# Block two of a two-block transformer kernel: its norm applied where the projections are emptied, and q's transposes further back

## The chip, the cores and the metric

The kernel runs on one core of a Trainium2 chip, as one launch. The metric is the device time of that launch in microseconds. Three runs of the kernel before gave 1977.19, 1979.81 and 1980.0 us.

## What is computed

`x` has 512 tokens of 1024 features, in float32. A first block (retention, differential attention, and a layer of 16384 single-neuron experts, "peer") changes it; then comes block two, the only part that the change touches. Cut to what matters:

```python
def second_block(x, ...):                      # x (1, 512, 1024)
    h = rms_norm(x, norm_g)                    # per token: x * rsqrt(mean(x*x) + eps) * g
    proj = h @ w_in                            # 4 * 128 tokens x D_IN
    q, k, v, qi, ki, wi, z_a, u_b, z_b, gates = split(proj)
    q = rope(rms_norm(q, q_norm_g)); k = rope(rms_norm(k, k_norm_g))
    qi = rope(qi) * 32 ** -0.5; ki = rope(ki); wi = wi * 8 ** -0.5
    # index scores choose min(256, 512 // 4) = 128 keys for each token
    iscore = sum over 8 heads of relu(qi @ ki.T) * wi
    a = attention(q, k, v, over the chosen keys) * silu(z_a)
    b = multiscale_pool(u_b, pool_w) * pool_scale * silu(z_b)
    g = sigmoid(gates + merge_bias)
    y = g[:, 0] * (a @ w_branch_a) + g[:, 1] * (b @ w_branch_b)
    return x + y @ w_out
```

The norm of a token is the product of a gain for each feature, `g`, and of one number for each token, `rsqrt(mean(x*x) + eps)`, here called the token's scale. Ahead of block two's norm stands block one's own final norm, so that the token's scale is that of both (`w.gained[3]`), and the gain is the product of both gains (`w.both_gains`).

## The kernel before

**The programs.** The order of work is written out by hand, one program for each engine: `two_tensor`, `two_scalar`, `two_vector`, `two_pool` and `two_sync` for block two. They meet in semaphores, whose names are in `Signals`. TensorE's program is a stream of products; the other engines feed and empty it. A float32 matrix is split in two parts, "high" and "low" (ScalarE writes the high part at L310, VectorE subtracts for the low one at L321), and each product is a group of three matmuls (L328 to L330), with 512 tokens or columns each.

**From x to h.** `combining` is the end of block one: VectorE adds the last bank to x (L1871). ScalarE squares x by halves (`square`, L2333), VectorE squares it with the gain (`gain`, L2588), sums (`last_mean`, L2597 to L2601), ScalarE takes the root (L401), and VectorE's `last_scale` (L2607) takes the reciprocal and writes, for each token tile, the identity times the scales of its 128 tokens: `spread_two` (L406). `LAST_TILES` does this in three steps: token tile 0, tiles 1 and 2, tile 3. TensorE's `turn` (L2138) multiplies each 128x128 tile of x by this diagonal, so that features come to stand in the partitions and the scale is applied on the way; there are 4 x 8 of these. ScalarE then writes `h_high` (L2355, with the gain), VectorE `h_low` (L2629), eight each, and the products begin.

**The projections.** They come in the order kv, index (qi, ki, wi), u_b, z_b, z_a, q, gates. kv, index, z_a and q are token-major, tokens in the partitions; u_b, z_b and the gates are feature-major, with the tokens along the row. When a projection's last chunk of weights is through, its four banks are emptied by ScalarE at L2364 (`gather`, with Silu for z_b and z_a), which adds to the semaphore `made`; the table `MADE` says what count each name begins at. The gates' 16 tiles are moved with `gate_moved`, and ScalarE takes their sigmoids in `open_gates` (L2483).

**What stands between.** `between` puts pieces of other work between the banks of a projection, by planned costs in us (`index_cost`, `choose_costs`, `norm_costs`). All engines walk through the same list, so that their orders agree. The pieces are the index scores (`scoring`: TensorE L2201, ScalarE relu L2422 and weighing L2427, then VectorE L2712 for token tile 1 and POOL L2103 for tiles 2 and 3, both of them sums over heads), the choice of keys on VectorE (L2731, L2734: maximum and replace), and then the attention, which begins with `prepare`: norm and rotation of q on VectorE (L2682 is the last), then q's 16 transposes on TensorE (L2169). `prepare` on TensorE yields 5.5, the planned us of products that pass before these transposes. POOL also makes the trailing means of u_b (L2111 to L2122).

**A row of scales** for feature-major work is made in block one at the program's start: POOL writes the scales to DRAM and reads them back, the same row in all partitions (`row_by_dram`, L1393).

## Time and profile before

| what | us |
|---|---|
| median of 3 runs | 1979.81 |
| the profiled execution, its own time | 1979.66 |
| its span in the profile | 1978.4 |
| TensorE busy with matmuls | 1955.4 (99%) |
| VectorE busy | 1214.7 (61%) |
| ScalarE busy | 722.4 (37%) |
| POOL busy | 876.3 (44%) |

The page has one execution; its times are in us from the span's start. PE is TensorE, DVE is VectorE, ACT is ScalarE. Matmuls overlap in their pipeline, so a matmul of 0.39 us is followed by the next 0.23 us after its start. In a timeline, a row gives the start, the busy time, the engine, the line, what is written and what is read, how many instructions are taken together, and in brackets how long the engine was idle before it and what ended that. Block two begins at 1616.8 us with its transposes.

### The profile page before, as it was taken

What the parts mean: (1) busy time and instruction counts of PE and PEld (TensorE: products, weight loads), DVE (VectorE), ACT (ScalarE), POOL (GpSimd) and SP (SyncE); (2) the same over time, 40 slices, a digit from 0 to 9 for tenths busy, and PEclk for the clock granted to TensorE, in tenths of its full rate; (3) what the DMA queues carried; (4) which work ended last, traced back from release to release, by engine and by line L of the source; (5) the groups of instructions that cost most, each with busy time, mean ns of one, the idle gap of its engine ahead of it and who ended that gap; (6) DMA issues with size and microseconds to landing.
All of it is one profiled execution on the core that took longest, in us unless ns stands there. A gap on an engine that the chain in (4) does not pass through costs nothing.

```text
span 1978.4 us, 23744 instructions
## 1 busy us (share of the span) xinstructions
PE 1955.4 (99%) x9127; PEld 1586.3 (80%) x9127; DVE 1214.7 (61%) x2185; ACT 722.4 (37%) x1044; POOL 876.3 (44%) x597
## 2 busy tenths in 40 slices
PE   8999999999999999999999999999999999999999
PEld 7777888888888766888888878888888888777787
DVE  4364442499999675222223588888888874795344
ACT  3335432332333344222223333333333334635452
POOL 1000000006878888887700677877787600720000
PEclk9999999999999999999999999999999999999999
DMA  7543333146666667866657799999999923232122
GB/s 252 170 138 118 128 108 127 43 146 146 146 146 144 137 120 205 238 149 146 144 187 249 254 376 355 368 382 358 353 378 354 390 74 96 86 88 62 44 95 85
DMA packets 178704, 375.18 MB, mean 190 GB/s; under 512 B 56928, under 2 KB 92256, under 8 KB 169120
## 3 DMA queue, kind: packets, MB, share of 16 engines
q1 hardware_dynamic: 109264, 277.03, 40.9%
q0 software_dynamic: 64112, 84.38, 16.4%
q10 hardware_dynamic: 5216, 12.26, 1.7%
q8 instruction: 72, 1.18, 0.3%
q14 instruction: 40, 0.33, 0.1%
HBM read 312.64 MB, written 60.95 MB: 189 GB/s over the span
## 4 chain that ended last, share of the span: by engine, by line
PE 93%; DVE 3%; issue 1%; ACT 1%; DMA 1%; ACTq 0%; SPq 0%; DVEq 0%
PE bank L1573 35%; PE bank L328 17%; PE bank L330 17%; PE bank L329 17%; PE bank L1453 1%; PE bank L2252 1%; PE bank L1189 1%; PE bank L2232 1%; PE bank L550 1%; PE bank L2241 1%; DVE x L1839 0%; PE bank L570 0%; DVE mix L930 0%; PE bank L418 0%; DVE v_low L1828 0%
## 5 line engine op out<-in xcount | busy, mean ns | idle before, releaser
L1427 POOL DMA_INDIRECT gates_scratch<-slot_gate,slot_place x256 | 440.9, 1722 | 300.1 <-DVE slot_place L1384 205.6
L1573 PE MATMUL bank<-xn_low,u_high 128*128 128x512 f32 x1024 | 409.8, 400 | 0.0
L1573 PE MATMUL bank<-xn_high,u_high 128*128 128x512 f32 x1024 | 399.5, 390 | 0.0
L1573 PE MATMUL bank<-xn_high,u_low 128*128 128x512 f32 x1024 | 398.1, 389 | 0.0
L1624 DVE TENSOR_TENSOR u_low<-u_raw,u_high 128x1024 fp32r<-128x1024 f32 x128 | 156.4, 1223 | 265.1 <-ACT u_high L1595 250.2
L328 PE MATMUL bank<-v_high,w_high 128*128 128x512 f32 x768 | 299.1, 389 | 1.4 <-DVE v_low L1828 1.4
L329 PE MATMUL bank<-v_low,w_high 128*128 128x512 f32 x768 | 298.8, 389 | 0.0
L330 PE MATMUL bank<-v_high,w_low 128*128 128x512 f32 x768 | 298.8, 389 | 0.0
L321 DVE TENSOR_TENSOR weights_low<-weights_raw,weights_high 128x1024 fp32r<-128x1024 f32 (+1 forms) x105 | 127.6, 1217 | 220.3 <-ACT weights_high L310 220.3
L1719 POOL DMA_INDIRECT row_unit<-units_scratch,slot_place x128 | 171.8, 1342 | 145.9 <-DMA units_scratch<-hidden 107.2
L1712 POOL DMA_INDIRECT row<-in_peer_v,row_places x128 | 192.8, 1506 | 81.6 <-DVE x L1839 48.1
L1573 PEld LDWEIGHTS bank<-xn_high,u_high 128*128 128x128 f32 x1024 | 192.1, 188 | 40.3
L1573 PEld LDWEIGHTS bank<-xn_low,u_high 128*128 128x128 f32 x1024 | 194.1, 190 | 34.8
L1573 PEld LDWEIGHTS bank<-xn_high,u_low 128*128 128x128 f32 x1024 | 192.2, 188 | 35.0
L1611 ACT ACTIVATE hidden<-bank 128x512 f32<-128x512 f32 x128 | 76.5, 598 | 383.1 <-PE bank L1573 303.0
L1775 ACT ACTIVATE v_high<-v_raw 128x2048 fp32r<-128x2048 f32 x64 | 122.7, 1918 | 206.5 <-PE bank L330 173.5
L310 ACT ACTIVATE weights_high<-weights_raw 128x1024 fp32r<-128x1024 f32 (+1 forms) x105 | 109.2, 1041 | 189.4 <-PE bank L330 178.4
L1828 DVE TENSOR_TENSOR v_low<-v_raw,v_high 128x2048 fp32r<-128x2048 f32 x64 | 146.5, 2288 | 47.6 <-ACT v_high L1775 41.1
L328 PEld LDWEIGHTS bank<-v_high,w_high 128*128 128x128 f32 x768 | 144.2, 188 | 32.1 <-DVE v_low L1828 2.5
L1839 DVE SCALAR_TENSOR_TENSOR x<-row,row_weight,x 128x1024 f32<-128x1024 f32 x128 | 164.1, 1282 | 7.4 <-DVE row_weight L1835 0.4
L330 PEld LDWEIGHTS bank<-v_high,w_low 128*128 128x128 f32 x768 | 144.2, 188 | 30.1
L329 PEld LDWEIGHTS bank<-v_low,w_high 128*128 128x128 f32 x768 | 144.2, 188 | 29.8
(339 smaller groups left out, 3043.5 us busy)
## 6 DMA issues: line engine op xcount, KB each, us to landing
u_raw<-in_peer_u SPq DMA_DIRECT2D x128, 512.0 KB
v_raw<-in_peer_v SPq DMA_DIRECT2D x64, 1024.0 KB
weights_raw<-in_w_in SPq DMA_DIRECT2D x62, 512.0 KB
hidden_scratch<-hidden SPq DMA_DIRECT2D x128, 192.0 KB
hidden_in<-hidden_scratch SPq DMA_DIRECT2D x32, 768.0 KB
gates_scratch<-nothing POOLq DMA_DIRECT2D x32, 512.0 KB, 2.9
gate_in<-gates_scratch SPq DMA_DIRECT2D x32, 512.0 KB
weights_raw<-in_w_out SPq DMA_DIRECT2D x16, 512.0 KB
```

The lines of the kernel that those rows point to most:

```text
L321: dve.engine.tensor_tensor(st.part(st.low[n % st.PAIRS], n), st.part(st.raw[n % st.RAW], n), st.part(st.high[n % st.PAIRS], n).bitcast(F32 ...
L328: engine.matmul(out, lh, rh, start=first, stop=False)
L329: engine.matmul(out, lh, rl, start=False, stop=False)
L330: return engine.matmul(out, ll, rh, start=False, stop=last)
L1427: pool.engine.indirect_dma_start(gates, bass.IndirectOffsetOnAxis(p.slot_place[t][:, i:i + 1], 0), p.slot_gate[t][:, i:i + 1], None, compu ...
L1573: step = pe.engine.matmul(m.bank[b][:, :], left[:, k, :], right[:, k, :], start=(done == 0), stop=(done == 3 * KT - 1))
L1624: dve.engine.tensor_tensor(p.u_low[j % U_PAIRS][:, :, :], p.u_raw[j % U_RAW][:, :, :], p.u_high[j % U_PAIRS][:, :, :].bitcast(F32), ALU.su ...
L1712: pool.engine.indirect_dma_start(p.row[i % ROWS][:, :], None, values, bass.IndirectOffsetOnAxis(p.row_places[:, i:i + 1], 0)).then_inc(s.r ...
L1719: pool.engine.indirect_dma_start(p.unit[:, i:i + 1], None, units, bass.IndirectOffsetOnAxis(p.slot_place[DENSE][:, i:i + 1], 0)).then_inc( ...
L1775: act.engine.activation(p.v_pair[n % 2][0][:, :, :], p.v_raw[n % 2][:, :, :], ACT.Copy).then_inc(s.v_high, 1)
L1828: v.tensor_tensor(low[:, :, :], p.v_raw[n % 2][:, :, :], high[:, :, :].bitcast(F32), ALU.subtract).then_inc(s.v_low, 1)
L1839: v.scalar_tensor_tensor(out=keep.x[:, 0, :], in0=p.row[i % ROWS][:, :], scalar=p.row_weight[:, i:i + 1], in1=keep.x[:, 0, :], op0=ALU.mul ...
```

## The change

It touches block two alone.

1. The transposes of x are plain: `transpose` against the identity in place of a product with `spread_two`. They wait for the additions to x and no longer for the scales. `spread_two` is gone; `last_scale` is one reciprocal, which adds to `norm_scale`.
2. h is now x times the gain, without the scale of a token. ScalarE's eight `h_high` stand ahead of the last square and the last root, VectorE's eight `h_low` ahead of the last `gain`, mean and scale.
3. The scale is applied where banks are emptied: for kv, index, z_a and q by ScalarE's `scale=w.gained[3][:, i:i + 1]` in the same instruction, and for ki and wi in VectorE's `move_keys`. u_b and z_b are emptied by VectorE, times `scale_row` (signal `row_scaled`, table `SCALED`); z_b's Silu is then ScalarE's, in place (`open_scaled`, L2384 of the changed kernel). u_b has no ScalarE instruction any more.
4. POOL writes the scales to DRAM and reads them back as a row at its start in block two, and multiplies the 16 gate tiles by it behind the means of u_b (`gate_scaled`); ScalarE's sigmoids wait for all 16.
5. TensorE's `prepare` yields 5.5 + `LATER`, which is 5.0.

```diff
-SPARE = 1.2
-MADE = {"kv": 0, "index": 4, "u_b": 8, "z_b": 12, "z_a": 16, "q": 20}
+SPARE, LATER = 1.2, 5.0
+MADE = {"kv": 0, "index": 4, "z_b": 8, "z_a": 12, "q": 16}
+SCALED = {"u_b": 0, "z_b": 4}
+LAST_SCALES = 3 + len(LAST_TILES)
...
 def two_pool(m, w):
     pool, s = m.pool, m.s
+    pool.wait_ge(s.norm_scale, LAST_SCALES)
+    row_by_dram(m, 1, w.gained[3], w.scale_row)
...
-    pool.wait_ge(s.made, MADE["u_b"] + 4)
+    pool.wait_ge(s.row_scaled, SCALED["u_b"] + 4)
...
+    pool.wait_ge(s.scale_row_ready, 32)
+    for half in range(2):
+        for branch in range(2):
+            for i in range(4):
+                part = w.gate[half][branch][:, i, :]
+                pool.wait_ge(s.gate_moved, 8 * half + 4 * branch + i + 1)
+                pool.engine.tensor_tensor(part, part, w.scale_row[:, :], ALU.mult).then_inc(s.gate_scaled, 1)
...
     def turn(t, columns):
-        pe.wait_ge(s.scales_spread, TT + t + 1)
+        for half in range(2):
+            pe.wait_ge(*outputs_added(m, half, t))
...
-            step = pe.engine.matmul(m.bank[b][:, t * P:t * P + P], keep.x[:, t, k * P:k * P + P], w.spread[:, t, :],
-                                    start=True, stop=True)
+            step = pe.engine.transpose(m.bank[b][:, t * P:t * P + P], keep.x[:, t, k * P:k * P + P], ident)
...
     def prepare():
         yield from norm_costs(A_HEADS)
-        yield 5.5
+        yield 5.5 + LATER
...
+    act.wait_ge(s.gains_ready, 2)
+    for k in range(KT):
+        act.wait_ge(s.turned, 3 * KT + k + 1)
+        act.engine.activation(w.h_high[:, k, :], m.bank[TURN_BANKS[k]][:, :], ACT.Copy, scale=w.both_gains[:, k:k + 1]).then_inc(s.turned_high, 1)
     square(3, 1)
     for _ in combining:
         pass
     root(2)
-    act.wait_ge(s.gains_ready, 2)
-    for k in range(KT):
-        act.wait_ge(s.turned, 3 * KT + k + 1)
-        act.engine.activation(w.h_high[:, k, :], m.bank[TURN_BANKS[k]][:, :], ACT.Copy, scale=w.both_gains[:, k:k + 1]).then_inc(s.turned_high, 1)
...
-            act.engine.activation(tensor[:, i, :], bank[:, 0:width], func).then_inc(s.made, 1)
+            act.engine.activation(tensor[:, i, :], bank[:, 0:width], func, scale=w.gained[3][:, i:i + 1]).then_inc(s.made, 1)
...
+    def open_scaled(i):
+        act.wait_ge(s.row_scaled, SCALED["z_b"] + i + 1)
+        act.engine.activation(w.mixed[:, i, :], w.mixed[:, i, :], ACT.Silu).then_inc(s.made, 1)
...
-    gather("u_b", w.pooled, between(spare, choosing, choosing, choosing))
+    project_scalar(m, "u_b", between(spare, choosing, choosing, choosing))
...
-    gather("z_b", w.mixed, between(spare, choosing), ACT.Silu)
+    project_scalar(m, "z_b", between(spare, choosing), open_scaled)
...
-        act.wait_ge(s.gate_moved, 16)
+        act.wait_ge(s.gate_scaled, 16)
...
-        dve.step(v.reciprocal(w.gained[3][:, tiles], w.gained[2][:, tiles]))
-        dve.settle()
-        spread_scales(m, keep, w.spread, w.gained[3], range(tiles.start, tiles.stop))
+        v.reciprocal(w.gained[3][:, tiles], w.gained[2][:, tiles]).then_inc(s.norm_scale, 1)
...
-    gain(2 * TT - 1)
-    last_mean(2)
-    last_scale(2)
     for k in range(KT):
         dve.wait_ge(s.turned_high, 3 * KT + k + 1)
         v.scalar_tensor_tensor(out=w.h_low[:, k, :], in0=m.bank[TURN_BANKS[k]][:, :], scalar=w.both_gains[:, k:k + 1],
                                in1=w.h_high[:, k, :].bitcast(F32), op0=ALU.mult, op1=ALU.subtract).then_inc(s.turned_low, 1)
+    gain(2 * TT - 1)
+    last_mean(2)
+    last_scale(2)
...
+    def scale_row(name, tensor):
+        def take(i):
+            dve.wait_ge(s.scale_row_ready, 32)
+            dve.wait_ge(s.multiplied, m.stream.summed(name, i))
+            v.tensor_tensor(tensor[:, i, :], m.bank[BANKS_OF.get(name, range(4))[i]][:, :], w.scale_row[:, :], ALU.mult).then_inc(s.row_scaled, 1)
+        return take
...
-    project_vector(m, "u_b", between(spare, choosing, choosing, choosing))
-    project_vector(m, "z_b", between(spare, choosing))
+    project_vector(m, "u_b", between(spare, choosing, choosing, choosing), scale_row("u_b", w.pooled))
+    project_vector(m, "z_b", between(spare, choosing), scale_row("z_b", w.mixed))
```

**Order on VectorE where block one ends**, before; `squares` and `junk_two` belong to `gain`, the `norm_small` rows to the mean and the scale:

```order
L2588 ISA junk_two,norm_small<-squares_230,gain_square 128x512 [waits last_squared]
L2588 ISA norm_small 128x1
L2588 ISA junk_two,norm_small<-squares_231,gain_square 128x512 [waits gained_squared,last_squared]
L2588 ISA norm_small 128x1
L2597 TENSOR_TENSOR norm_small<-norm_small 128x1 [waits gained_squared]
L2597 TENSOR_TENSOR norm_small<-norm_small 128x1
L2599 TENSOR_SCALAR norm_small<-norm_small 128x1 [waits vector_step]
L2601 SCALAR_TENSOR_TENSOR norm_small<-norm_small 128x1 [waits vector_step]
L2607 RECIPROCAL norm_small<-norm_small 128x1 [waits norm_root]
L406 TENSOR_SCALAR spread_two<-ident,norm_small 128x128 [waits vector_step]
L2629 SCALAR_TENSOR_TENSOR h_low<-bank,both_gains,h_high 128x512 [waits turned_high] x8
L393 TENSOR_SCALAR norm_small<-norm_small 128x4
```

The same place in the changed kernel:

```order
L2626 RECIPROCAL norm_small<-norm_small 128x2 [waits norm_root]
L2607 ISA junk_two,norm_small<-squares_230,gain_square 128x512 [waits last_squared]
L2607 ISA norm_small 128x1
L2643 SCALAR_TENSOR_TENSOR h_low<-bank,both_gains,h_high 128x512 [waits turned_high] x8
L2607 ISA junk_two,norm_small<-squares_231,gain_square 128x512 [waits gained_squared,last_squared]
L2607 ISA norm_small 128x1
L2616 TENSOR_TENSOR norm_small<-norm_small 128x1 [waits gained_squared]
L2616 TENSOR_TENSOR norm_small<-norm_small 128x1
L2618 TENSOR_SCALAR norm_small<-norm_small 128x1 [waits vector_step]
L2620 SCALAR_TENSOR_TENSOR norm_small<-norm_small 128x1 [waits vector_step]
L2626 RECIPROCAL norm_small<-norm_small 128x1 [waits norm_root]
```

The split into `h_low` has moved ahead of the last half of the gained sums and of the last reciprocal, and no `spread_two` is written. ScalarE's row has its eight `h_high` ahead of the last square and root in the same way.

**Order on ScalarE at z_b's last chunk**, before; `relu` at L2422 empties a bank of index scores, L2427 weighs it:

```order
L310 ACTIVATE weights_high_63<-weights_raw_60 128x1024 [waits multiplied,weights_arrived1]
L2364 ACTIVATE z_b<-bank 128x512 [waits multiplied] x2
L2422 ACTIVATE relu_185<-bank 128x512 [waits index_summed,index_scored]
L2427 ACTIVATE relu_185<-relu_185,ki_wi 128x512 [waits index_relu]
L2364 ACTIVATE z_b<-bank 128x512 [waits multiplied]
L2422 ACTIVATE relu_184<-bank 128x512 [waits index_summed,index_scored]
```

The same place in the changed kernel, with the silus at L2384, relus at L2441 and their weighing at L2446:

```order
L310 ACTIVATE weights_high_63<-weights_raw_60 128x1024 [waits multiplied,weights_arrived1]
L2384 ACTIVATE z_b<-z_b 128x512 [waits row_scaled] x2
L2441 ACTIVATE relu_185<-bank 128x512 [waits index_summed,index_scored]
L2446 ACTIVATE relu_185<-relu_185,ki_wi 128x512 [waits index_relu]
L2384 ACTIVATE z_b<-z_b 128x512 [waits row_scaled]
L2441 ACTIVATE relu_184<-bank 128x512 [waits index_summed,index_scored]
```

The row is the same, but the silus now wait for `row_scaled`, which is VectorE's. There the two first evictions (L2667) stand behind VectorE's half of the weight split (L321):

```order
L2760 MATCH_REPLACE index_total_186<-index_top,index_total_187 128x256 [waits vector_step]
L321 TENSOR_TENSOR weights_low_66<-weights_raw_60,weights_high_63 128x1024 [waits weights_high]
L2667 TENSOR_TENSOR z_b<-bank,scale_row_two 128x512 [waits multiplied] x2
L2757 MAX index_top<-index_total_186 128x8 [waits vector_step]
L2760 MATCH_REPLACE index_total_187<-index_top,index_total_186 128x256 [waits vector_step]
L2667 TENSOR_TENSOR z_b<-bank,scale_row_two 128x512 [waits multiplied]
```

The evictions come into a row that had maximum and replace (L2757, L2760) only.

**Order on TensorE at q's first transposes**, before:

```order
L330 MATMUL bank<-h_high,weights_low_67 128x512
L2169 MATMUL bank<-ident,q 128x128 [waits mixed,rotated]
L2169 MATMUL bank<-ident,q 128x128 x3
L328 MATMUL bank<-h_high,weights_high_62 128x512 [waits gate_moved,weights_low]
L329 MATMUL bank<-h_low,weights_high_62 128x512
L330 MATMUL bank<-h_high,weights_low_65 128x512
L328 MATMUL bank<-h_high,weights_high_62 128x512
```

The same place in the changed kernel; it is the first chunk's last groups, then the transposes, then the second chunk:

```order
L328 MATMUL bank<-h_high,weights_high_62 128x512 [waits gate_moved]
L329 MATMUL bank<-h_low,weights_high_62 128x512
L330 MATMUL bank<-h_high,weights_low_65 128x512
L328 MATMUL bank<-h_high,weights_high_62 128x512
L329 MATMUL bank<-h_low,weights_high_62 128x512
L330 MATMUL bank<-h_high,weights_low_65 128x512
L2183 MATMUL bank<-ident,q 128x128 [waits mixed,rotated]
L2183 MATMUL bank<-ident,q 128x128 x3
L328 MATMUL bank<-h_high,weights_high_63 128x512 [waits weights_low]
L329 MATMUL bank<-h_low,weights_high_63 128x512
L330 MATMUL bank<-h_high,weights_low_66 128x512
```

Eight groups of three products that stood behind the four transposes stand ahead of them now, and the transposes are followed by a product that waits for the next pair of weights. On ScalarE and VectorE the rows of this place are unchanged.

## Rows read from the trace of the kernel before

**Rows 1.** The page: TensorE's busy tenths in 40 slices, and the chain that ended last.
```profile
PE   8999999999999999999999999999999999999999
...
PE 93%; DVE 3%; issue 1%; ACT 1%; DMA 1%; ACTq 0%; SPq 0%; DVEq 0%
```

**Rows 2.** Timeline of TensorE at the start of block two: start, us busy, instruction.
```profile
1616.83 1.50 PE L2138 MATMUL bank<-spread_two,x 128*128 128x128 f32 x12
1619.48 6.07 PE L2138 MATMUL bank<-spread_two,x 128*128 128x128 f32 x52 [1.15 <-DVE spread_two L406]
1625.71 0.35 PE L328 MATMUL bank<-weights_high,h_high 128*128 128x256 f32 x1 [0.15 <-DVE h_low L2629]
```

**Rows 3.** Busy us by window: PE, PEld, DVE, ACT, POOL, then clock, DMA, GB/s.
```profile
1670.00:1684.00 14.00, 11.62 (x64) 7.87 (x63) 6.13 (x13) 9.21 (x18) 1.01 (x1) 1.00 0.13 37
1783.80:1867.30 83.50, 82.09 (x480) 64.24 (x480) 36.89 (x97) 45.91 (x117) 0.00 (x0) 1.00 0.17 51
```

**Rows 4.** Timeline of TensorE, index scores of token tiles 1 (first), 2 and 3.
```profile
1674.96 0.71 PE L2201 MATMUL bank<-index_k,index_q 32*128 32x256 f32 x8 [1.33 <-ACT relu L2422]
...
1679.68 0.93 PE L2201 MATMUL bank<-index_k,index_q 32*128 32x384 f32 x8 [1.05 <-ACT relu L2422]
...
1687.60 0.93 PE L2201 MATMUL bank<-index_k,index_q 32*128 32x384 f32 x8
...
1703.58 1.14 PE L2201 MATMUL bank<-index_k,index_q 32*128 32x512 f32 x8
```

**Rows 5.** Timeline of TensorE, three groups of transposes against the identity.
```profile
8.07 5.45 PE L526 MATMUL bank<-ident,x 128*128 128x128 f32 x24 [1.30 <-DMA x<-in_x]
...
1774.96 0.60 PE L2169 MATMUL bank<-ident,q 128*128 128x128 f32 x4
...
1897.09 1.91 PE L2293 MATMUL bank<-ident,q 128*128 128x128 f32 x16
```

**Rows 6.** Timelines of VectorE and ScalarE at the start of block two.
```profile
1618.35 0.68 DVE L1871 TENSOR_TENSOR x<-x,bank 128x512 f32<-128x512 f32 x1
...
1624.81 5.36 DVE L2629 SCALAR_TENSOR_TENSOR h_low<-bank,both_gains,h_high 128x512 fp32r<-128x512 f32 x8 [2.33 <-ACT h_high L2355]
...
1624.09 4.73 ACT L2355 ACTIVATE h_high<-bank,both_gains 128x512 fp32r<-128x512 f32 x8 [2.13 <-PE bank L2138]
```

**Rows 7.** DMA issues of the first 60 us: count, KB each, us to landing.
```profile
scale_row<-scale_rows_scratch POOLq DMA_DIRECT2D x1, 256.0 KB, 6.4
...
scale_rows_scratch<-mix_small POOLq DMA_DIRECT2D x1, 2.0 KB, 10.6
```

**Rows 8.** Timeline of VectorE at the index sums and at z_b's last chunk.
```profile
1679.57 0.48 DVE L2712 SCALAR_TENSOR_TENSOR bias<-relu,ki_wi,bias 128x256 f32<-128x256 f32 x1 [0.28 <-ACT relu L2422]
...
1701.81 1.53 DVE L321 TENSOR_TENSOR weights_low<-weights_raw,weights_high 128x1024 fp32r<-128x1024 f32 x1 [2.74 <-ACT weights_high L310]
```

**Rows 9.** Timeline of ScalarE at the same places.
```profile
1672.07 0.66 ACT L2422 ACTIVATE relu<-bank 128x256 f32<-128x256 f32 x2
...
1680.59 0.49 ACT L2422 ACTIVATE relu<-bank 128x384 f32<-128x384 f32 x1 [1.06 <-PE bank L2201]
...
1686.43 0.49 ACT L2422 ACTIVATE relu<-bank 128x384 f32<-128x384 f32 x1 [0.17 <-POOL bias L2103]
...
1701.68 1.24 ACT L2364 ACTIVATE z_b<-bank 128x512 f32<-128x512 f32 x2
1702.82 0.59 ACT L2422 ACTIVATE relu<-bank 128x512 f32<-128x512 f32 x1
```

**Rows 10.** VectorE by line, 1684 to 1714: busy, mean ns, then idle before.
```profile
L321 DVE TENSOR_TENSOR weights_low<-weights_raw,weights_high 128x1024 fp32r<-128x1024 f32 x6 | 7.9, 1324 | 11.3 <-ACT weights_high L310 11.3
```

**Rows 11.** Timeline of VectorE at the end of q's rotation and in the attention.
```profile
1773.03 0.42 DVE L2682 TENSOR_TENSOR q<-rotary_work 128x256 f32<-128x256 f32 x1
...
1784.04 1.22 DVE L321 TENSOR_TENSOR weights_low<-weights_raw,weights_high 128x1024 fp32r<-128x1024 f32 x1 [1.16 <-ACT weights_high L310]
```

**Rows 12.** POOL by line and form, 1680 to 1745: count, busy, mean ns, idle.
```profile
L2115 POOL TENSOR_TENSOR summing<-summing 128x512 f32<-128x512 f32 x10 | 12.5, 1248 | 0.8
```

More of the change, by code:

```diff
@@ L82, in __init__ @@
     def __init__(self, nc):
-        self.tensor_step, self.scalar_step, self.vector_step, self.pool_step = semaphores(
-            nc, "tensor_step scalar_step vector_step pool_step")
+        self.scalar_step, self.vector_step, self.pool_step, self.gate_scaled = semaphores(
+            nc, "scalar_step vector_step pool_step gate_scaled")
         self.tables_arrived, self.lambda_arrived, self.subln_arrived, self.alibi_arrived, self.decay_arrived = semaphores(
@@ L137, in __init__ @@
             nc, "tables_two_arrived rotary_arrived rotary_reduced rotary_ready gains_ready last_squared gained_squared")
-        (self.made, self.kiw_moved, self.heads_squared, self.rotated, self.keys_twice, self.index_four, self.two_turned, self.two_moved, self.index_weight) = semaphores(
-            nc, "made kiw_moved heads_squared rotated keys_twice index_four "
+        (self.made, self.row_scaled, self.kiw_moved, self.heads_squared, self.rotated, self.keys_twice, self.index_four, self.two_turned, self.two_moved, self.index_weight) = semaphores(
+            nc, "made row_scaled kiw_moved heads_squared rotated keys_twice index_four "
                 "two_turned two_moved index_weight")
@@ L206, in __init__ @@
         self.s = s = Signals(nc)
-        self.pe = Lane(nc.tensor, s.tensor_step)
+        self.pe = Lane(nc.tensor, None)
         self.act = Lane(nc.scalar, s.scalar_step)
@@ L1949, in __init__ @@
         self.keys = rows.tensor("keys", [P, KV_HEADS, T], F32)
-        rows.at += KV_HEADS * T * 4
+        self.scale_row = rows.tensor("scale_row_two", [P, T], F32)
+        rows.at += T * 4
         self.q = rows.tensor("q", [P, TT, T], F32)
@@ L1974, in __init__ @@
         early = Region(nc, p.scores_at)
-        self.spread = early.tensor("spread_two", [P, TT, P], F32)
+        early.at += TT * P * 4
         self.squares = [early.tensor(f"squares{i}", [P, BANK], F32) for i in range(4)]
@@ L2156, in freed @@
         def freed(i):
+            if name in SCALED:
+                return s.row_scaled, SCALED[name] + i + 1
             return (s.kiw_moved, i + 1) if name == "index" else (s.made, MADE[name] + i + 1)
@@ L2363, in make @@
             bank = m.bank[BANKS_OF.get(name, range(4))[i]]
-            act.engine.activation(tensor[:, i, :], bank[:, 0:width], func).then_inc(s.made, 1)
+            act.engine.activation(tensor[:, i, :], bank[:, 0:width], func, scale=w.gained[3][:, i:i + 1]).then_inc(s.made, 1)
         project_scalar(m, name, pieces, make)
+    def open_scaled(i):
+        act.wait_ge(s.row_scaled, SCALED["z_b"] + i + 1)
+        act.engine.activation(w.mixed[:, i, :], w.mixed[:, i, :], ACT.Silu).then_inc(s.made, 1)
+    act.wait_ge(s.norm_scale, LAST_SCALES)
     gather("kv", w.kv, None)
@@ L2641, in move_keys @@
         dve.wait_ge(s.made, MADE["index"] + i + 1)
-        v.tensor_copy(w.kiw[:, i, :], m.bank[BANKS_OF["index"][i]][:, QUERIES:QUERIES + COLUMNS]).then_inc(s.kiw_moved, 1)
+        dve.wait_ge(s.norm_scale, LAST_SCALES)
+        v.tensor_scalar(w.kiw[:, i, :], m.bank[BANKS_OF["index"][i]][:, QUERIES:QUERIES + COLUMNS], w.gained[3][:, i:i + 1], None,
+                        ALU.mult).then_inc(s.kiw_moved, 1)
+    def scale_row(name, tensor):
[4 more added lines that the diff above has]
+        return take
     scaling = residual()
```

## The prediction

> **What bounds the kernel.** The page says it at once: TensorE is busy in all 40 slices, and the chain that ended last is almost wholly its matmuls [rows 1]. So time moves only where TensorE waits, or where its own list of instructions gets shorter. Everything the change touches lies behind 1609 us, so I looked for TensorE's idle time there, stretch by stretch. Three places have some. At 1618.3 us, between block one's last products and block two's first, TensorE sends 12 records of block two's transposes, waits 1.15 us for a `spread_two` tile of VectorE, sends 52 more, and starts its first product at 1625.71 [rows 2]. From 1670 to 1684 it is busy for 11.62 of 14.00 us [rows 3], and both waits there are for ScalarE's relus: 1.33 and 1.05 us [rows 4]. In block two's attention it is busy for 82.09 of 83.50 us [rows 3]; the granted clock is 1.00 in both stretches. Other engines' waits cost nothing here.
>
> **The lead-in.** Before, each of the 32 transposes is a float32 product with a scaled diagonal and leaves two records; 52 of them take 6.07 us, the last one's own 0.27 included, so 0.114 us each, and 64 make 7.3 us. After, they are transposes against the identity, one record each, like q's: 4 in 0.60 and 16 in 1.91 us, 0.11 us each [rows 5]. So 32 make 3.5 us: 3.8 us fewer. The wait of 1.15 us goes too, since nothing of the norm is ahead of them any more. What is late next: x and the banks. The last addition to x starts at 1618.35 and takes 0.68 us [rows 6]; without the spread tile in front of it it is some 0.2 us earlier and lands at 1618.8. TensorE has sent 18 transposes by then (1616.83 + 18 x 0.11 = 1618.8) and needs it just there, so 0 to 0.2 us are lost. The first transpose of the last token tile is then done at 1616.8 + 25 x 0.11 + 0.27 = 1619.9, ScalarE's `h_high` follows, VectorE's `h_low` 0.72 us behind it, and the first product 0.90 us behind that (1624.09, 1624.81, 1625.71 before [rows 2, 6]): 1621.5. That is **4.2 us** earlier; TensorE now waits about 1.1 us for this chain where it waited 0.15. ScalarE and VectorE are free by then, because the last square, the last gained sum and their root stand behind the split, where the products of `kv` cover them.
>
> **The row of scales** is written to DRAM and read back on POOL's queue. The same pair at the program's start needed 10.6 and 6.4 us to land [rows 7], 17.0 together. The scales are ready near 1628, the first use is VectorE's first `u_b` bank near 1668: cost nothing, covered by 20 us of products.
>
> **u_b.** ScalarE loses four evictions, VectorE gets them, at 0.68 us each (a bank addition's time [rows 6]), some 0.6 from one to the next. Before, ScalarE's relus stood behind an eviction that waited for TensorE's own product, and TensorE's next scores for those relus. Now nothing is in between: four relus take 1.3 us (two in 0.66 [rows 9]) and end before TensorE is back, which has 0.7 us of scores [rows 4] and two groups of three products, 1.4 us, to send first. The waits of 1.33 and 1.05 go: **2.4 us**. Something comes back. The relus of token tile 2 wait for the last of eight index sums on VectorE, which ended at 1679.57 + 0.48 = 1680.05 [rows 8]; with four evictions in its row but no waits for ScalarE it ends near 1679.2 (1672.4 + 0.2 + 8 x 0.5 + 4 x 0.6). From the relu at 1680.59 to the end of the one at 1686.43 go 6.3 us [rows 9], a table load among them, so the fourth relu ends at 1685.6, while TensorE's next scores come at 1687.60 - 2.4 = 1685.2 [rows 4]: **0.5 us** back, or none to 1.0.
>
> **z_b** is where I expect a new wait. ScalarE's row is weight split, two silus, relu; TensorE's last scores wait for that relu. Before: silus at 1701.68, right behind the split, relu at 1702.82 [rows 9], scores at 1703.58 [rows 4], just in time. Now the silus read what VectorE has scaled, and VectorE does its own half of the weight split first: 1701.81 + 1.53 = 1703.34 [rows 8], two evictions to 1704.6, second silu to 1705.1, relu to 1705.7. TensorE, which is at this place as before relative to both, waits **2.1 us**; if VectorE's split takes its usual 1.22 us, 1.8. VectorE itself has room: its six weight splits between 1684 and 1714 waited 11.3 us for ScalarE [rows 10], and four evictions are 2.4.
>
> **q's transposes.** LATER puts them behind 8 more groups of three products, 8 x 0.68 = 5.4 us: from 1774.96 [rows 5] to 1780.4. Their input was ready at 1773.03 + 0.42 = 1773.5 [rows 11], so nothing waited and nothing is won. ScalarE keeps its row and now stands longer before the first move, with a weight split behind it; that split ends near 1782.7, VectorE's near 1784, and the products that need it come at 1787. The attention ends some 4 us later among the products, with 38 groups still behind it. Cost: nothing.
>
> **Gates.** POOL multiplies 16 gate tiles, 1.25 us each [rows 12], on an engine that was idle. The last comes about 1.3 us behind the last gate's move, and ScalarE's sigmoids start some 0.4 us later; the weight split behind them has 5 us of room. Beside the attention eight of them can slow VectorE: its split took 1.53 us with POOL at work, 1.22 without [rows 8, 11]. I take **0.3 us**, between 0 and 1.5. A rule of the Trainium skill says more (SBUF — State Buffer, "SBUF: two separate sides"): a VectorE operation with two SBUF inputs and a reading GpSimd operation exclude each other for a whole instruction; by it each meeting would cost up to 1.25 us and the sum above could be some 1 us smaller. The 0.3 us more in the row speak for less.
>
> **Sum:** 4.2 + 2.4 - 0.5 - 2.1 - 0.3 = 3.7 us. The profiled execution took 1979.66 us (span 1978.4), its neighbours' median is 1979.81, so both say the same: 1979.7 - 3.7 = **1976.0 us**, 0.19% less. A measurement here tells about 0.2% (4.0 us, so 1975.7) from no change.
>
> **Rivals.**
> A. The z_b wait doesn't come: the relu finds ScalarE free, or VectorE's split is earlier. For: the same path had room in the scores before. Against: the orders on both engines. Gain 5.8 us, 1973.9. Chance 0.15.
> B. The transposes run at the rate of the program's first ones, 24 in 5.45 us, 0.22 each [rows 5]. Then they end at 1616.8 + 32 x 0.22 = 1623.9, the last tile's first at 1622.7, the first product starts at 1624.3: 1.4 us instead of 4.2, sum 0.9, 1978.8. Against: 32 later ones, right between products, ran at 0.11, and the granted clock is 1.00 wherever I looked [rows 3]. The Trainium skill (TensorE: Matmul & The Clock Gate, "Part 4: PE-mode transpose") says that transposes don't count as work for the clock's monitor. By that rule this rival is the forecast. Chance 0.08.
> C. The index chain and POOL cost more than I took: a second wait at the scores of tile 2 or 3, or VectorE's scores late in the attention. 2 us more are lost: 1978.0. Chance 0.17.
> D. Slower: VectorE's lateness reaches q's rotation. It works without a pause from 1713 to 1777, so what it is late at the start stays. If none of its eight evictions were absorbed, the rotation would end at 1773.5 - 4.2 + 4.8 = 1774.1, with TensorE there at 1780.4 - 3.7 = 1776.7. It decides from 2.6 us of further delay, and the kernel is slower from 6.3 us; at 8 us it takes 1981.4. Against: 11.3 us of idle splits [rows 10]. Chance 0.08.
>
> **How the numbers follow.** The forecast has 0.52, its own range is 1974.8 to 1977.5. A quarter to a half of it lies below 1975.7. With A that makes 0.42 for faster, 0.50 for no change (the rest of it, B, C), 0.08 for slower. Range 1973.4 to 1979.1: from A to B.
>
> **What would show it.** Right: 32 records of transposes in 3.5 us, no wait for `spread_two`, first product at 1621.5; no wait for a relu near 1670; one of about 2 us before the last scores near 1700, with ScalarE's two silus just before the relu; no wait at q. Wrong: transposes at 0.22 us; scores that never wait; TensorE waiting for `weights_low` or `rotated`.

## The result: 4 us slower, and the profile after

The changed kernel takes 1983.65 us (median of 16 runs, 1981.59 to 1986.71), the kernel before 1979.7 (median of 16, most of them beside it). The ratio is 1.0026, 95% interval 1.0018 to 1.0033: 3.6 to 6.5 us slower. The forecast was 1976.0 with a range of 1973.4 to 1979.1. The profiled execution is the slowest of the 16, 1986.71 us with a span of 1985.4. That is 7.0 us more than the span before, and 2.25 us of them lie ahead of block two, where nothing was changed (block two starts at 1619.08 in place of 1616.83, and between 1614.4 and 1617.7 in the runs below). So stretches of block two are compared here, not its absolute times.

TensorE's timeline and waits in the changed kernel, at the start of block two and at the index scores:

```profile
1619.08 3.66 PE L2151 MATMUL bank<-ident,x 128*128 128x128 f32 x32
1623.68 0.36 PE L328 MATMUL bank<-weights_high,h_high 128*128 128x256 f32 x1 [0.95 <-DVE h_low L2643]
...
1675.12 0.93 PE L2215 MATMUL bank<-index_k,index_q 32*128 32x384 f32 x8
...
1683.43 0.93 PE L2215 MATMUL bank<-index_k,index_q 32*128 32x384 f32 x8 [0.37 <-ACT relu L2441]
...
1701.70 1.60 PE L2215 MATMUL bank<-index_k,index_q 32*128 32x512 f32 x8 [2.18 <-ACT relu L2441]
```

Against [rows 2]: 32 records in 3.66 us, no `spread_two`, and 4.60 us from the first transpose to the first product where it was 8.88. Against [rows 4]: the two waits near 1675 and 1680 are gone, a small one has come at token tile 2's second scores and one of 2.18 us ahead of the last scores.

Further on in TensorE's timeline, q's transposes and the worst place of the attention:

```profile
1780.11 0.60 PE L2183 MATMUL bank<-ident,q 128*128 128x128 f32 x4
...
1800.57 0.49 PE L2246 MATMUL bank<-keys,q_turned 64*128 64x128 f32 x4
...
1803.50 0.47 PE L328 MATMUL bank<-h_high,weights_high 128*128 128x512 f32 x1 [2.17 <-ACT gate_two L2528]
```

Behind these scores, VectorE's and ScalarE's timelines (L2788 is VectorE's score step, L2470 ScalarE's exponential, L2528 the move of a gate's bank):

```profile
1801.10 0.29 DVE L2788 CUSTOM_DVE_ANT_0 weights<-bank,bias 128x128 f32<-128x128 f32 x1 [4.64 <-PE bank L2246]
...
1801.43 0.40 ACT L2470 ACTIVATE weights<-weights,small_two 128x128 f32<-128x128 f32 x1 [2.03 <-DVE small_two L2788]
...
1801.83 1.04 ACT L310 ACTIVATE weights_high<-weights_raw 128x1024 fp32r<-128x1024 f32 x1
1802.78 0.57 ACT L2528 ACTIVATE gate_two<-bank 128x512 f32<-128x512 f32 x1
```

VectorE had waited 4.64 us for the scores and ScalarE 2.03 us for VectorE; ScalarE's weight split and its move of a gate's bank stand behind that exponential, and TensorE's next product waits for this bank.

All waits of TensorE in the attention, 1787 to 1879 (waited for, us in total, times, longest), and before, 1783 to 1868:

```profile
PE bank L2255 <- ACT turned L2478: 3.2, 9, 1.0
PE bank L328 <- ACT gate_two L2528: 2.2, 1, 2.2
PE bank L2246 <- DVE small_two L2788: 1.5, 2, 1.1
```

```profile
PE bank L2241 <- ACT turned L2459: 1.3, 2, 1.0
```

And TensorE by window in the changed kernel (busy us, then the granted clock):

```profile
1700.00:1704.00 4.00, 2.30 (x10) 0.78 0.47 135
1704.00:1708.00 4.00, 4.00 (x16) 0.79 0.00 0
...
1804.00:1808.00 4.00, 4.00 (x17) 0.58 0.45 131
```

Behind both waits of over 2 us the granted clock fell below 1.00, between these two places it is 1.00. The ledger of block two, from TensorE's marks in the two timelines:

| stretch of TensorE | before | after | difference | forecast |
|---|---|---|---|---|
| first transpose to first product | 8.88 | 4.60 | -4.28 | -4.2 |
| first index scores to token tile 2's first | 8.34 | 5.81 | -2.53 | -2.4 |
| to token tile 3's first scores | 15.80 | 16.24 | +0.44 | +0.5 |
| to the last scores | 8.10 | 10.34 | +2.24 | +2.1 |
| to the mixing products (clock 0.78) | 48.80 | 50.39 | +1.59 | 0 |
| mixing products to the transposes of `a` (L2293, after L2307) | 144.71 | 151.99 | +7.28 | +0.3 |

The rest is equal to 0.01 us. Together the rows make 4.74 us, and the first four are within 0.15 us of the forecast. All of the miss is in the last two.

### The profile page after: what moved, and what is told of

Read it like the earlier page. It is cut to its first block, busy times and chain, and to the rows that moved or that the text cites. A ratio compares the mean times of both kernels' runs of the same rounds, so it can differ in the third digit from the quotient of the medians.

```text
span 1985.4 us, 23702 instructions
## 1 busy us (share of the span) xinstructions
PE 1956.6 (99%) x9095; PEld 1585.1 (80%) x9095; DVE 1222.4 (62%) x2189; ACT 721.9 (36%) x1040; POOL 901.5 (45%) x615
## 4 chain that ended last, share of the span: by engine, by line
PE 92%; DVE 4%; ACT 2%; issue 2%; DMA 0%; POOL 0%; ACTq 0%; DVEq 0%
PE bank L1573 35%; PE bank L328 17%; PE bank L330 17%; PE bank L329 17%; PE bank L1453 1%; PE bank L1189 1%; PE bank L550 1%; DVE v_low L1828 1%; PE bank L2266 1%; PE bank L2246 1%; DVE x L1839 1%; PE bank L570 0%; PE bank L2255 0%; DVE mix L930 0%; DMA x<-in_x 0%
## 5 line engine op out<-in xcount | busy, mean ns | idle before, releaser
L321 DVE TENSOR_TENSOR weights_low<-weights_raw,weights_high 128x1024 fp32r<-128x1024 f32 (+1 forms) x105 | 127.8, 1219 | 213.6 <-ACT weights_high L310 211.3
L1719 POOL DMA_INDIRECT row_unit<-units_scratch,slot_place x128 | 176.2, 1377 | 145.4 <-DMA units_scratch<-hidden 106.7
L1712 POOL DMA_INDIRECT row<-in_peer_v,row_places x128 | 188.7, 1474 | 82.4 <-DVE x L1839 48.9
```

The costliest lines, as they stand in the source:

```text
L321: dve.engine.tensor_tensor(st.part(st.low[n % st.PAIRS], n), st.part(st.raw[n % st.RAW], n), st.part(st.high[n % st.PAIRS], n).bitcast(F32 ...
L1712: pool.engine.indirect_dma_start(p.row[i % ROWS][:, :], None, values, bass.IndirectOffsetOnAxis(p.row_places[:, i:i + 1], 0)).then_inc(s.r ...
L1719: pool.engine.indirect_dma_start(p.unit[:, i:i + 1], None, units, bass.IndirectOffsetOnAxis(p.slot_place[DENSE][:, i:i + 1], 0)).then_inc( ...
```

## The experiments

Each was timed in three or five rounds against the kernel before (1979.3 to 1979.6 in those groups). The changed kernel's median, 1983.65 us, is from its own group of runs; the ratios, all against the kernel before, tie the groups together. Each trace is one execution, and where it lies far from the median, the text says so. "Kernel 5" is the kernel of experiment 5.

**1. LATER back to 0.**

```diff
-SPARE, LATER = 1.2, 5.0
+SPARE, LATER = 1.2, 0.0
```

> The changed kernel with LATER = 0. Theory M (misaligned rows): the 7.3 us lost between the mixing products and the transposes of a come from TensorE's attention standing 8 product groups behind ScalarE's row, so that a gate bank's move on ScalarE stands behind exponentials that wait for TensorE. Then these waits go, but TensorE meets q's rotation, which was ready at 1778.2 while it would arrive at 1774.7: one wait of about 3.5 us for `rotated` and a clock that falls behind it (1.5 us); total about 1982, 1.5 to 2 us faster than the changed kernel. Rival L (load): POOL's gate products slow the attention by themselves; then the loss of 7 us stays and the wait of 3.5 us comes on top: about 1988.

1982.79 us (ratio 1.0017, 1.0007 to 1.0026; the trace is of the fastest execution, 1980.78). The attention's waits for a gate move and for VectorE are gone, and TensorE waits at q instead:

```profile
1774.32 0.48 PE L2183 MATMUL bank<-ident,q 128*128 128x128 f32 x1 [3.39 <-DVE q L2708]
```

Behind this wait the granted clock is 0.77 and 0.80 in two windows of 4 us. So the 5.0 cover a rotation that is late, and cost about what they save. That q's rotation is late is the changed kernel's own doing:

**2. LATER 0, and POOL's gate products held until the rotation is done.**

```diff
     pool.wait_ge(s.scale_row_ready, 32)
+    pool.wait_ge(s.rotated, 4)
     for half in range(2):
```

> The changed kernel with LATER = 0, and POOL's gate products held until q's rotation is done (it waits for `rotated` 4 before the first). Theory P (shared path): four of VectorE's rotary products took 1.47 us in place of 0.42 because POOL's four gate products ran beside them. Then they take 0.42 again, `rotated` is ready 4.2 us earlier, TensorE doesn't wait at q, and the kernel takes about 1977, 2.5 us less than before the change. Rival: the rotation is late for another reason (VectorE's evictions of u_b and z_b); then the 1.4 us products or the wait at q stay and it takes 1980 to 1982.

1976.73 us (0.9986, 0.9977 to 0.9995), 6 us less than experiment 1. In the traces the stretch from the mixing products to the transposes of `a` takes 144.84 us in place of 149.96: the wait of 3.39 is gone, and the other 1.7 go with the fall of the clock behind it. The cause stands in VectorE's and POOL's timelines. In the changed kernel:

```profile
1771.66 1.47 DVE L2705 TENSOR_TENSOR rotary_work<-q,cosine 128x256 f32<-128x256 f32 x1
1773.05 2.93 DVE L2705 TENSOR_TENSOR rotary_work<-q,sine 128x256 f32<-128x256 f32 x2
1775.91 1.51 DVE L2705 TENSOR_TENSOR rotary_work<-q,cosine 128x256 f32<-128x256 f32 x1
1777.45 0.42 DVE L2707 TENSOR_TENSOR q<-rotary_work 128x256 f32<-128x256 f32 x1
...
1771.55 5.58 POOL L2135 TENSOR_TENSOR gate_two<-gate_two,scale_row_two 128x512 f32<-128x512 f32 x4 [26.75 <-ACT gate_two L2528]
```

With the products held (the rotary products are at L2706 there, POOL's at L2136):

```profile
1768.68 0.43 DVE L2706 TENSOR_TENSOR rotary_work<-q,cosine 128x256 f32<-128x256 f32 x1
1769.02 0.76 DVE L2706 TENSOR_TENSOR rotary_work<-q,sine 128x256 f32<-128x256 f32 x2
1769.69 0.42 DVE L2706 TENSOR_TENSOR rotary_work<-q,cosine 128x256 f32<-128x256 f32 x1
...
1770.82 1.22 DVE L321 TENSOR_TENSOR weights_low<-weights_raw,weights_high 128x1024 fp32r<-128x1024 f32 x1
1771.96 0.69 DVE L2758 MAX8 index_top<-index_total 128x8 f32<-128x512 f32 x1
...
1774.52 2.26 DVE L321 TENSOR_TENSOR weights_low<-weights_raw,weights_high 128x1024 fp32r<-128x1024 f32 x1 [1.08 <-ACT weights_high L310]
...
1771.14 6.80 POOL L2136 TENSOR_TENSOR gate_two<-gate_two,scale_row_two 128x512 f32<-128x512 f32 x4 [29.31 <-DVE q L2709]
```

Four rotary products of 0.42 us took 1.47 to 1.51 beside POOL's, 4.2 us in all; once POOL stays away they take 0.42. The held products then meet two weight splits and a maximum. The split at 1770.82 began ahead of POOL's first product and keeps its 1.22 us, while that product takes 2.05 in place of 1.27; the one at 1774.52 takes 2.26; the maximum stays at 0.69. Both slowed kinds read two SBUF tiles. The Trainium skill has this as a rule (SBUF — State Buffer, "SBUF: two separate sides"): such a VectorE operation and a GpSimd operation that reads SBUF exclude each other, and the one that starts first keeps the shared ports for its whole length. With that rule, the trace agrees: each rotary product is 1.05 us longer, most of a product of POOL, and at 1770.82 it is POOL that pays.

**3. The kernel before, with the 5.0 alone.**

```diff
         yield from norm_costs(A_HEADS)
-        yield 5.5
+        yield 10.5
```

> The kernel before, with only the 5.0 added to what TensorE's prepare yields. Theory M: it alone brings waits for ScalarE's gate moves and turned weights in the attention and costs 5 to 7 us: 1985 to 1987. Rival L: without POOL's gate products the attention has room, the delay costs nothing: 1979.7.

1986.7 us (1.0039, 1.0025 to 1.0054). Mixing products to transposes of `a` take 151.85 us, the changed kernel's 151.99, and the wait is at the same place:

```profile
1803.56 0.47 PE L328 MATMUL bank<-h_high,weights_high 128*128 128x512 f32 x1 [2.17 <-ACT gate_two L2509]
```

Against the kernel before, the delay alone adds 7.14 us to this stretch, of the changed kernel's 7.28. So these us are the delay's, and POOL's products beside the attention add nothing that the trace shows.

**4. z_b's silus two banks later in ScalarE's row.**

```diff
-    project_scalar(m, "z_b", between(spare, choosing), open_scaled)
+    project_scalar(m, "z_b", between(spare, choosing), lambda i: open_scaled(i - 2) if i > 1 else None)
+    open_scaled(2)
+    open_scaled(3)
```

> The changed kernel with z_b's four silus two banks later in ScalarE's row, so that the relu stands ahead of them. Theory Z: the wait of 2.18 us ahead of the last index scores goes, and with it the fall of the granted clock to 0.78 and 0.79 over the next 8 us (1.6 us of the ledger): 3.5 to 3.9 us faster than the changed kernel, about 1980. Rival: the clock falls there for another reason, then only 2.2 us: 1981.5. Rival 2: the relu then waits for POOL's sums and nothing is won: 1983.7.

1980.66 us (1.0009, 0.9999 to 1.0018), 3.0 less than the changed kernel by the medians, between the theory's 3.5 to 3.9 and the rival's 2.2. In the two traces the first transpose to the mixing products takes 3.87 us less, the wait and the clock's fall both. The forecast chain is in the changed kernel's timelines, VectorE and ScalarE:

```profile
1697.68 1.52 DVE L321 TENSOR_TENSOR weights_low<-weights_raw,weights_high 128x1024 fp32r<-128x1024 f32 x1 [2.74 <-ACT weights_high L310]
1699.13 1.28 DVE L2667 TENSOR_TENSOR z_b<-bank,scale_row_two 128x512 f32<-128x512 f32 x2
...
1699.84 1.23 ACT L2384 ACTIVATE z_b<-z_b 128x512 f32<-128x512 f32 x2 [2.19 <-DVE z_b L2667]
1700.97 0.58 ACT L2441 ACTIVATE relu<-bank 128x512 f32<-128x512 f32 x1
```

ScalarE waits 2.19 us for VectorE, which does its weight split first, and the relu stands behind the silus. With the silus later the scores come without a wait:

```profile
1697.42 0.71 PE L2215 MATMUL bank<-index_k,index_q 32*128 32x512 f32 x4
```

**5. Experiments 2 and 4 together** (no new line).

> LATER = 0, gate products held until q's rotation is done, and z_b's silus two banks later, together. Theories M, P and Z add up: from the 1976.7 us of the held kernel the wait of 2.18 us goes and some of the clock's fall behind it: 1973.5 to 1974.5, a gain of about 0.3% over the kernel before. Rival: the last index scores are then early for POOL's sums or for VectorE's choice of keys and a wait comes back: 1976.

1972.11 us (six runs, 1971.79 to 1973.63), ratio 0.9966, 0.9953 to 0.9978: faster than both kernels, and 1.4 us below what was expected. Its granted clock is 1.00 over the whole span. In its trace block two is 6.3 us shorter than before; the other 1.3 of 7.6 us lie ahead of it, where nothing was changed.

**6. The 5.0 on all three engines**, in the changed kernel: `yield 5.5 + LATER` in ScalarE's and VectorE's `prepare` too.

> The changed kernel with LATER = 5.0 added on ScalarE's and VectorE's prepare too, so that the three rows are shifted together. Theory M (misaligned rows): the waits in the attention go, the rotation is still covered: about 1976.5, 7 us faster than the changed kernel. Rival N (the attention is simply too late, and its waits come from its own chain with less work beside it): the 7 us stay, 1983, or waits move behind the gates' products: 1980.

1983.98 us (1.002, 1.0011 to 1.0029): the theory of mere misalignment fell. The trace is of the fastest execution, 1980.41 us. In it the waits changed their kind and hardly their sum; 1782 to 1872:

```profile
PE bank L2246 <- DVE small_two L2788: 5.9, 3, 2.3
PE bank L2255 <- ACT turned L2478: 0.5, 2, 0.3
```

The longest, 2.35 us, in VectorE's and TensorE's timelines:

```profile
1813.06 1.22 DVE L321 TENSOR_TENSOR weights_low<-weights_raw,weights_high 128x1024 fp32r<-128x1024 f32 x1 [1.88 <-ACT weights_high L310]
1814.20 0.68 DVE L2853 TENSOR_TENSOR b_low<-z_b,b_high 128x512 fp32r<-128x512 f32 x1
1814.80 0.42 DVE L2788 CUSTOM_DVE_ANT_0 weights<-bank,bias 128x256 f32<-128x256 f32 x1
...
1815.37 0.70 PE L2246 MATMUL bank<-keys,q_turned 64*128 64x256 f32 x4 [2.35 <-DVE small_two L2788]
```

VectorE's score step stands in its row behind a weight split that waits 1.88 us for ScalarE, and TensorE's next scores wait for it.

**7. POOL's 16 gate products left out**, LATER 0: the gates go into the sigmoids without the tokens' scales.

> LATER = 0 and POOL's 16 gate products left out (the gates then lack the tokens' scales; sigmoids follow the moves). Theory P: the rotary products take 0.42 us, no wait at q, and the time is that of the held kernel, 1976.7, since the other products and the holding cost nothing. Rival: products beside the attention or ahead of the sigmoids cost something too: then 1 to 2 us less, 1975.

1976.25 us (0.9982, 0.9973 to 0.9991), 0.5 below experiment 2, within the scatter of both. The rotary products take 0.42 us. Once they don't meet the rotation, the gate products cost some 0.5 us at most, which these runs don't tell from nothing.

**8. LATER = 2.5.**

> The changed kernel with LATER = 2.5, four product groups (2.7 us) in place of eight. The wait at q falls from 3.39 to some 0.7 us. Theory M: the wait of 2.17 us for a gate move comes from a shift of 5.4 us, so 2.7 us are within its slack of 3.3 and the attention runs nearly as before: 1979 to 1980. Rival: any shift blocks ScalarE's row, the loss is proportional: 1982.

1981.35 us (1.0009, 1.0 to 1.0018; the trace, 1979.41 us, has the clock at 1.00 throughout block two). The wait at q is 0.71 as expected, and the 2.17 us for the gate's bank are gone, as the theory had it. But the changed kernel's other waits all stay, 3.2 us for turned weights and 1.5 for VectorE: 4.7 us where some 1.3 were expected. By the median the rival was nearer.

**9. ScalarE waits for u_b's banks again**, in kernel 5, without emptying them.

```diff
-    project_scalar(m, "u_b", between(spare, choosing, choosing, choosing))
+    project_scalar(m, "u_b", between(spare, choosing, choosing, choosing), lambda i: act.wait_ge(s.multiplied, m.stream.summed("u_b", i)))
```

> The fastest kernel so far (LATER 0, gate products held, silus late; 1972.1 us), and ScalarE again waits for each of u_b's banks, as it did before the change, without emptying them. Theory U: the two waits of TensorE for a relu (1.33 and 1.05 us before the change) came from relus that stood in ScalarE's row behind a wait for a product; without the eviction's 0.6 us some 0.7 and 0.45 us of them come back: 1973.2. Rival: they came from the evictions' own time; then nothing comes back: 1972.1.

1974.01 us, 1.9 more than kernel 5 and 0.8 more than expected (in the traces, 1.1 more from the first to the last index scores). The waits are back, at 0.84 and 0.56 us:

```profile
1668.66 0.71 PE L2216 MATMUL bank<-index_k,index_q 32*128 32x256 f32 x8 [0.84 <-ACT relu L2442]
...
1672.90 0.93 PE L2216 MATMUL bank<-index_k,index_q 32*128 32x384 f32 x8 [0.56 <-ACT relu L2442]
```

The relu's place behind a wait for a product made most of them; the rest of 1.33 and 1.05, 0.49 us each, fits the eviction's own time, which is left out here.

**10. Each transpose of x done twice**, in kernel 5.

```diff
-            step = pe.engine.transpose(m.bank[b][:, t * P:t * P + P], keep.x[:, t, k * P:k * P + P], ident)
+            pe.engine.transpose(m.bank[b][:, t * P:t * P + P], keep.x[:, t, k * P:k * P + P], ident)
+            step = pe.engine.transpose(m.bank[b][:, t * P:t * P + P], keep.x[:, t, k * P:k * P + P], ident)
```

> The fastest kernel so far with each transpose of x done twice (64 in place of 32). Theory T: the transposes lie wholly on the path at 0.114 us each, and the h chain hangs on the last tile's: 32 more cost 3.6 us, 1975.7. Rival: the wait of 0.95 us behind them for h_low takes some of it up: 2.7 us, 1974.8.

1975.99 us, 3.9 more by the medians; in the traces (this one is of the fastest execution, 1974.3 us), first transpose to first product takes 7.34 us in place of 4.61, 2.73 more, and the wait of 0.95 is gone. The trace is with the rival: the last tile's own transposes now cover part of the h chain. The medians are nearer to the first; with a scatter of some 1 us in each they don't decide it.

**11. The kernel before with the 5.0 on all three engines.**

> The kernel before with 5.0 added to prepare on TensorE, ScalarE and VectorE alike, no gate products on POOL. Theory S: the waits for VectorE's score step with shifted rows (1.94, 2.35 and 1.57 us) come from the row itself, where that step stands behind a weight split that waits for ScalarE, and the attention is 5 us later among fewer gate groups: then they are here too, 1984 to 1985. Rival C: they came from VectorE being slowed by POOL's products: then they are gone and it takes 1980.

1984.69 us (1.0032, 1.002 to 1.0045). The waits for the score step are here without any product of POOL (1.48, 2.35 and 1.56 us). So they come from the rows.

**12. LATER = -1.2 in kernel 5.**

> The fastest kernel so far with LATER = -1.2: TensorE takes q's transposes two product groups earlier (1.4 us). q's rotation is ready 1.7 us ahead of them now, so no wait there; the attention's one wait of 1.00 us is for a turned weight and moves with the rows. Expected: no difference, 1972.1 within 1 us. If the attention's place were a lever in both directions, 1 us less.

1986.71 us (1.0036, 1.0022 to 1.005): 14.6 us more for two product groups, far outside what was expected. The waits from 1776 to 1878, and one of them in ScalarE's and TensorE's timelines:

```profile
PE bank L2256 <- ACT turned L2479: 10.7, 15, 1.3
PE bank L2247 <- DVE small_two L2791: 1.5, 2, 1.1
```

```profile
1847.94 0.60 ACT L2531 ACTIVATE gate_two<-bank 128x512 f32<-128x512 f32 x1 [2.61 <-PE bank L330]
1848.44 0.59 ACT L2479 ACTIVATE turned<-bank 128x512 f32<-128x512 f32 x1
...
1849.17 0.63 PE L2256 MATMUL bank<-ident,weights 128*128 128x128 f32 x4 [1.27 <-ACT turned L2479]
```

ScalarE has the move of a gate's bank ahead of the turned weights, and this move waits for a product of TensorE, whose products of the gates now stand two groups further back. So ScalarE waits for TensorE, and then TensorE for ScalarE. Eight of the fifteen waits are of this kind, 8.9 of the 10.7 us. The granted clock stays at 1.00.

**13. -1.2 on all three engines, in kernel 5.**

> The fastest kernel with -1.2 added to prepare on all three engines, not on TensorE alone. Theory M (rows must match): the 12 us of waits in the attention that -1.2 on TensorE alone brought go, only the wait for q's rotation (0.93 us) stays: 1973 to 1974. Rival S (the place of the attention among the groups is what costs): they stay, 1980 to 1986.

1979.32 us (1.0001, 0.9991 to 1.0011), where 1973 to 1974 was expected with matching rows and 1980 or more without an effect of theirs. Matching rows took 12.2 us of attention waits down to 5.6. The trace is of the slowest of ten executions, 1983.12 us, at a mean granted clock of 0.996 where the others have 0.997 to 0.999. At the last of its waits, 2.25 us at 1862.54, TensorE's windows show the clock at its lower level, 1.2 of 2.4 GHz:

```profile
1860.00:1864.00 4.00, 1.75 (x9) 0.70 0.38 131
1864.00:1868.00 4.00, 4.00 (x16) 0.50 0.00 0
1868.00:1872.00 4.00, 4.00 (x14) 0.52 0.00 0
1872.00:1876.00 4.00, 4.00 (x19) 1.00 0.00 0
```

**14. LATER = 1.2 in kernel 5.**

> The fastest kernel with LATER = 1.2, on TensorE alone: q's transposes two product groups later. Theory M: the rows no longer match, some waits for ScalarE's turned weights come, 2 to 4 us: 1974 to 1976. Rival: a small shift later is within the slack of ScalarE's row: 1972.1.

1980.14 us (1.0006, 0.9996 to 1.0016), 8 more than kernel 5: 5.6 us of waits, and a clock of 0.76, 0.50 and 0.89 in three windows of 4 us behind the longest, 1.55 us. Neither guess was near.

TensorE's waits in the attention, in us (summed from each timeline, without the one for q), and the median time, side by side. In kernel 5 POOL's gate products are held; in the changed kernel they are not, and with no delay (experiment 1) its attention has 1.5 us of waits all the same:

| added to prepare | TensorE alone | all three engines |
|---|---|---|
| -1.2 (kernel 5) | 12.2, 1986.7 us | 5.6, 1979.3 us |
| 0 (kernel 5) | 1.4, 1972.1 us | the same kernel |
| 1.2 (kernel 5) | 5.6, 1980.1 us | not tried |
| 2.5 (changed kernel) | 4.7, 1981.4 us | not tried |
| 5.0 (changed kernel) | 6.9, 1983.7 us | 6.3, 1984.0 us |
| 5.0 (kernel before) | 6.6, 1986.7 us | 5.6, 1984.7 us |

## Why the prediction was wrong

**The lead-in** held: 4.28 us against 4.2, transposes in 3.66 against 3.5, the new wait 0.95 against 1.1. The rate of the later rows of [rows 5] was the right one, the granted clock over the transposes is 1.00, and rival B fell; the rule on transposes that spoke for it does not show here.

**u_b** held: both relu waits gone (2.53 against 2.4) and a wait of 0.37 back at token tile 2's second scores, for the reason given. Experiment 9 shows the mechanism.

**z_b** held in its wait, 2.18 against 2.1, by the chain given. What the sum lacked is the clock behind it: 1.59 us in this trace. Experiments 1, 7 and 8 have the same wait of 2.18 and no fall (48.8 us to the mixing products), experiments 2 and 6 have it (50.4). It is a risk, not a fixed price: the executions of experiment 7, one and the same program, run from 1973.9 us at a mean granted clock of 1.00 to 1978.1 at 0.998.

**q's transposes** is the step that failed: "Cost: nothing" was 7.28 us. Waits of TensorE in the attention are 5.6 of them (6.9 against 1.3); the other 1.7 are, by estimate, the slowed clock behind the wait of 2.17, as behind z_b's. The "nothing" was argued from the input's readiness and from the number of groups left. Neither is what holds the attention together. Its 32 steps pass TensorE, VectorE, ScalarE and TensorE again, and between two of them each engine has other pieces in a fixed row. At 1800.57 TensorE sends scores; ScalarE's exponential for them is ahead of a weight split and of the move of a gate's bank; TensorE's next product wants that bank and waits 2.17 us, and the granted clock is 0.58 in the window behind it. Experiment 3 shows that the delay does this alone, experiments 6 and 11 that shifting all rows together doesn't mend it, experiments 12 and 13 that 1.2 us less breaks it, on TensorE alone or on all three, and experiment 14 that 1.2 more on TensorE does. So 5.5 is a place at which these rows fit, and every other value tried brought 4.7 to 12.2 us of waits against 1.4. Shown is that both the match of the rows (12.2 against 5.6 us of waits at -1.2) and the place among the groups count; at 5.0 matching the rows changes the kind of the waits and hardly their sum. The traces name the piece for the longest waits: the gate's bank at 5.0 on TensorE alone, VectorE's score step behind a weight split at 5.0 on all three, the turned weights behind a gate's move at -1.2. For the shorter waits, and at 1.2 and 2.5, it stays open.

**The gates** were mis-sized by the wrong row. From 1.53 against 1.22 us for a weight split [rows 8, 11] I took 0.3 us for all, and discounted the rule of the two SBUF inputs. The first four products met the most exposed work, the rotation, at 1.05 us each: 4.2 us on VectorE. In the changed kernel the 5.0 hid this (`q` ready at 1778.2, TensorE there at 1780.1); experiment 1 shows it at 3.39 us of TensorE. So the two steps belong together: the delay covers the gate products' damage and costs as much (1983.65 us with it, 1982.79 without).

**The rivals.** D had q's rotation late, but from eight evictions on VectorE and 8 us of delay; those were absorbed. Its time, 1981.4, is nearer to the result than the forecast by accident. C had VectorE's scores late in the attention, through POOL and at 2 us; such waits came, but experiment 11 has them without any product of POOL. No rival had the attention's rows as a cause. The slowest case was put at 1981.4 us, since the term that failed stood at nothing, with no bound above it; so the range, which ended at rival B's 1979.1, could not hold the result.

## What to carry to other kernels

A delay in one engine's hand-written row is not free because its input is ready: follow the next items of that row through the rows of the other engines to the first shared bank, and don't price a shift by the number of covering products. Before putting work on an idle GpSimd, list what VectorE does in those microseconds, and price each VectorE operation with two SBUF inputs at up to a whole GpSimd operation (here 1.05 us of 1.27). Where a delay seems to be needed, look for what made the other side late; here, with the delay at 0, one wait on POOL was worth 6 us. And try the place of such a chain in both directions after each change: here 1.2 us of it either way cost 7 to 15 us.

## What the runs showed of the hardware

- VectorE's product of two SBUF tiles went from 0.42 to 1.47 us beside POOL's 128x512 products, its weight split from 1.22 to 2.26; a maximum stayed at 0.69. A split that had begun first kept its 1.22, and POOL's product beside it took 2.05 in place of 1.27.
- A granted clock below 1.00 came with nine of the fourteen waits of TensorE of 1.9 us and more in block two, and not only with those. In windows of 4 us it was 0.58 behind 2.17 us (changed kernel), 0.77 behind 3.39 (experiment 1), 0.50 at and behind 2.25 (13), 0.57 behind 1.94 (6), 0.50 behind 1.55 (14) and 0.61 behind 1.48 (11). It stayed at 1.00 behind the 2.18 us ahead of the last index scores in three traces of six, behind a wait of 2.35 us in experiment 6, and behind all seventeen waits of up to 1.3 us in experiment 12. In experiment 4 it stayed at 1.00 behind 2.17 us and was 0.69 some 10 us later, behind a wait of 1.00.
- Such a fall cost 1.6 us where nothing else differed: 50.4 against 48.8 us from the last index scores to the mixing products.
